# Decoder layer with routed experts: Silu on ScalarE in place of Tanh, and the low parts of the transposed hidden tile ahead of the weights' low parts

**Profile.** One profiled execution on the slowest core, in us unless ns is written; L12 is line 12 of the kernel. 1 busy time (PEld: TensorE's weight loads), 2 busy tenths in 40 slices (PEclk: granted clock), 3 DMA queues, 4 the chain that ended last, 5 costly groups with the idle time before them and its releaser, 6 DMA issues. The chain is left out here.

```text
span 2445.2 us, 33063 instructions
## 1 busy us (share of the span) xinstructions
PE 2136.6 (87%) x9378; PEld 1684.6 (69%) x9379; DVE 1860.5 (76%) x1893; ACT 1296.2 (53%) x1248; POOL 451.2 (18%) x374
## 2 busy tenths in 40 slices
PE   5868787975799999899999899999989999999980
PEld 2736466763587778787787778778867777888770
DVE  4576644456688797988878987898798898888895
ACT  2343523223556565656655655665566656555761
POOL 1000001006012211212211111311121222121313
PEclk8978788975799999999999999999999999999995
DMA  8222330357689798978987997998799998987997
GB/s 259 90 69 74 124 112 23 114 172 264 231 263 340 259 347 290 339 248 279 346 282 263 346 314 257 315 364 295 257 327 336 314 333 283 310 259 252 311 367 261
DMA packets 321005, 629.07 MB, mean 257 GB/s; under 512 B 26132, under 2 KB 37140, under 8 KB 320968
## 3 DMA queue, kind: packets, MB, share of 16 engines
q1 hardware_dynamic: 303128, 577.37, 68.3%
q0 software_dynamic: 15520, 47.01, 8.1%
q10 hardware_dynamic: 2320, 4.21, 0.5%
HBM read 587.16 MB, written 41.37 MB: 257 GB/s over the span
## 5 line engine op out<-in xcount | busy, mean ns | idle before, releaser
L1599 DVE TENSOR_TENSOR wlo<-rawB,whi 128x2048 fp32r<-128x2048 f32 x216 | 491.9, 2287 | 134.6 <-ACT whi L1042 134.2
L1599 DVE TENSOR_TENSOR wlo<-rawA,whi 128x2048 fp32r<-128x2048 f32 x219 | 498.6, 2287 | 86.1 <-ACT whi L1042 86.0
L2047 PE MATMUL bank<-whi,xTh 128*128 128x512 f32 x1152 | 459.9, 399 | 18.0 <-DVE wlo L1599 10.0
L1042 ACT ACTIVATE whi<-rawB 128x2048 fp32r<-128x2048 f32 x216 | 409.1, 1914 | 115.3 <-ACTq L1132 35.1
L1042 ACT ACTIVATE whi<-rawA 128x2048 fp32r<-128x2048 f32 x219 | 414.8, 1910 | 98.5 <-PE bank L2045 85.2
L2049 PE MATMUL bank<-whi,xTl 128*128 128x512 f32 x1152 | 452.9, 393 | 0.0
L2048 PE MATMUL bank<-wlo,xTh 128*128 128x512 f32 x1152 | 451.1, 392 | 0.0
L456 POOL DMA_INDIRECT acc_d<-y_sb,idx_s x52 | 97.9, 1883 | 1251.6 <-ACT y_sb L1173 1167.9
L2047 PE MATMUL bank<-whi,HTh 128*128 128x512 f32 x576 | 237.9, 413 | 39.0 <-DVE HTl L1681 39.0
L2047 PEld LDWEIGHTS bank<-whi,xTh 128*128 128x128 f32 x1152 | 216.9, 188 | 74.2 <-DVE wlo L1599 14.3
L2049 PEld LDWEIGHTS bank<-whi,xTl 128*128 128x128 f32 x1152 | 216.8, 188 | 50.0
(11 more groups left out here) (289 smaller groups left out, 3270.8 us busy)
## 6 DMA issues: line engine op xcount, KB each, us to landing
rawA<-in_expert_w_dram SPq DMA_DIRECT2D x219, 1024.0 KB, 7.7
rawB<-in_expert_w_dram SPq DMA_DIRECT2D x219, 1024.0 KB, 8.3
b1s<-in_expert_b_dram SPq DMA_DIRECT2D x148, 256.0 KB
rawA<-in_w_ada_dram SPq DMA_DIRECT2D x24, 1024.0 KB, 5.4
rawA<-in_w_in_dram SPq DMA_DIRECT2D x8, 512.0 KB, 6.1
rawA<-in_w_out_dram SPq DMA_DIRECT2D x4, 1024.0 KB, 6.2
T<-in_x_dram SPq DMA_DIRECT2D x16, 256.0 KB, 2.9
x_d<-T SPq DMA_DIRECT2D x16, 256.0 KB, 2.0
```

Of the source, the lines that this page charges most:

```text
L1042: A(unit_hi(v), src, ACT.Copy).then_inc(e_hi, 1)
L1599: V.tensor_tensor(unit_lo(v), (rawA if v % 6 < 3 else rawB)[:, v % 3, :], unit_hi(v).bitcast(f32), ALU.subtract).then_inc(e_lo, 1)
L2047: mm(dst, ah[:, k0 + k, :], wh, start=first, stop=False)
```

**Starting point.**

| | us |
|---|---|
| median of 3 runs | 2447.22 |
| lowest, highest | 2445.52, 2447.36 |
| profiled execution | 2446.87 |
| its span | 2445.2 |
| TensorE matmuls busy in the span | 2136.6 (87%) |
| VectorE busy | 1860.5 (76%) |
| ScalarE busy | 1296.2 (53%) |
| GpSimd busy | 451.2 (18%) |

**Reference program.**

```python
def clamped_swiglu_expert(xb, w1, b1, w2, b2):
    hgu = xb @ w1 + b1                       # w1: 1024 x 2048
    g, u = jnp.split(hgu, 2, axis=-1)
    g = jnp.minimum(g, SWIGLU_LIMIT)         # 7.0
    u = jnp.clip(u, -SWIGLU_LIMIT, SWIGLU_LIMIT)
    return ((u + 1.0) * (g * jax.nn.sigmoid(SWIGLU_ALPHA * g))) @ w2 + b2   # alpha 1.702, w2: 1024 x 1024
```

**Patch.** ScalarE computes silu(alpha g) = alpha g sigmoid(alpha g) in place of tanh(alpha g / 2). VectorE's combine of th and g is gone, u + 1 is multiplied by th itself, and the constant factor in the row weights is 1 / alpha in place of 0.5. One small Silu stands ahead of the loop over passes. ScalarE makes HTh of half 0 in turn 6, between hi of unit 9 and the second gate function, in place of turn 7. VectorE makes HTl of half 0 in turn 6, ahead of lo of unit 9, and lo of unit 10 in turn 8, after the second u chain; it is followed by HTl of half 1 and lo of unit 11.

```diff
--- before.py
+++ after.py
@@ -344,7 +344,7 @@
         e_g = sem("e_g")
         e_u = sem("e_u")
         e_th = sem("e_th")
-        e_gs = sem("e_gs")
+        e_tiny = sem("e_tiny")
         e_H = sem("e_H")
         e_htp = sem("e_htp")
         e_hth = sem("e_hth")
@@ -1121,12 +1121,25 @@
             act.sem_inc(e_fold, 6)
             x_hi(0, 0)
             x_hi(0, 1)
+            A(tiny[:, 1:2], mhalf[:, 0:1], ACT.Silu).then_inc(e_tiny, 1)
 
             def body(p, nb):
                 nbn = act.value_load(pass_tab[0:1, 1, ds(p + 1, 1)], min_val=0, max_val=2)
                 inc = 3 - nb
                 at = lambda i, blk: 2 * i + (blk + 1) * inc
                 blocks = range(nb)
+
+                def hidden_high(i):
+
+                    act.wait_ge(e_htp, 4 * p + at(i, 0))
+                    A(HTh[:, 4 * i:4 * i + 4, :], bk[6][:, :].rearrange("p (k s) -> p k s", s=P),
+                      ACT.Copy).then_inc(e_hth, inc)
+                    if nb == 2:
+                        act.wait_ge(e_htp, 4 * p + at(i, 1))
+                        A(HTb[:, 4 * i:4 * i + 4, 0:HB],
+                          bk[7][:, 256 * i:256 * i + 256].rearrange("p (k s) -> p k s", s=HB),
+                          ACT.Copy).then_inc(e_hth, inc)
+
                 if nb == 1:
                     act.wait_ge(e_fold, 6 * p + 6)
                     act.sem_inc(e_fold, 6)
@@ -1136,24 +1149,19 @@
                         fold_up(p, n, 2 * (n % 2) + 1, e_main, 8 * p + 2 * n + 2)
                     if v in (2, 6):
                         hi(p, v + 3)
+                        if v == 6:
+                            hidden_high(0)
                         i = (v - 2) // 4
                         for blk in blocks:
                             n = rows_of(blk)
                             act.wait_ge(e_g, 4 * p + at(i, blk))
-                            A(th[0:n, blk, :], g_sb[0:n, blk, :], ACT.Tanh, scale=ALPHA / 2).then_inc(e_th, inc)
+                            A(th[0:n, blk, :], g_sb[0:n, blk, :], ACT.Silu, scale=ALPHA).then_inc(e_th, inc)
                         continue
-                    if v in (7, 9):
-                        i = 0 if v == 7 else 1
-                        act.wait_ge(e_htp, 4 * p + at(i, 0))
-                        A(HTh[:, 4 * i:4 * i + 4, :], bk[6][:, :].rearrange("p (k s) -> p k s", s=P),
-                          ACT.Copy).then_inc(e_hth, inc)
-                        if nb == 2:
-                            act.wait_ge(e_htp, 4 * p + at(i, 1))
-                            A(HTb[:, 4 * i:4 * i + 4, 0:HB],
-                              bk[7][:, 256 * i:256 * i + 256].rearrange("p (k s) -> p k s", s=HB),
-                              ACT.Copy).then_inc(e_hth, inc)
                     if v == 8:
                         x_hi(p + 1, 0)
+                        hi(p, v + 3)
+                        hidden_high(1)
+                        continue
                     if v == 11:
                         y_out(p, 0, nb)
                         with act.If(nbn == 2):
@@ -1186,6 +1194,7 @@
                             body(p, 2)
                         with act.If(nb == 1):
                             body(p, 1)
+            act.wait_ge(e_tiny, 1)
             A(tiny[:, 1:2], mhalf[:, 0:1], ACT.Copy).then_inc(e_end, 1)
 
 
@@ -1536,7 +1545,7 @@
                 link(V.reciprocal(rsm[:, two], sm[:, two]))
                 link(V.tensor_tensor(w4[:, two, :], w4[:, two, :], rsm[:, two].rearrange("p (t a) -> p t a", a=1)
                                      .to_broadcast([P, 2, TOPK]), ALU.mult))
-                V.tensor_scalar(pair[:, n, 1].bitcast(f32), flat4(w4), 0.5, None, ALU.mult)
+                V.tensor_scalar(pair[:, n, 1].bitcast(f32), flat4(w4), 1.0 / ALPHA, None, ALU.mult)
                 V.scalar_tensor_tensor(loci[:, n], flat4(i8f), float(2 * PER), loci[:, n], ALU.mult, ALU.add)\
                  .then_inc(s_loc, 1)
                 if j:
@@ -1646,6 +1655,18 @@
                     V.tensor_tensor(y_sb[0:HB, 1, BANK * ch:BANK * ch + BANK], bk[2 * ch + 1][0:HB, :],
                                     fold[:, ch, :], ALU.add).then_inc(e_fsum, 1)
 
+                def hidden_low(i):
+
+                    dve.wait_ge(e_hth, 4 * p + at(i, 0))
+                    V.tensor_tensor(HTl[:, 4 * i:4 * i + 4, :], bk[6][:, :].rearrange("p (k s) -> p k s", s=P),
+                                    HTh[:, 4 * i:4 * i + 4, :].bitcast(f32), ALU.subtract).then_inc(e_htl, inc)
+                    if nb == 2:
+                        dve.wait_ge(e_hth, 4 * p + at(i, 1))
+                        V.tensor_tensor(HTb[:, 4 * i:4 * i + 4, HB:P],
+                                        bk[7][:, 256 * i:256 * i + 256].rearrange("p (k s) -> p k s", s=HB),
+                                        HTb[:, 4 * i:4 * i + 4, 0:HB].bitcast(f32), ALU.subtract)\
+                            .then_inc(e_htl, inc)
+
                 if nb == 1:
                     dve.wait_ge(e_fsum, 6 * p + 6)
                     dve.sem_inc(e_fsum, 6)
@@ -1658,12 +1679,6 @@
                             bias(2 * i, blk)
                             g = g_sb[0:rows_of(blk), blk, :]
                             V.tensor_scalar(g, g, LIMIT, None, ALU.min).then_inc(e_g, inc)
-                    if v in (3, 7):
-                        for blk in blocks:
-                            n = rows_of(blk)
-                            dve.wait_ge(e_th, 4 * p + at(i, blk))
-                            V.scalar_tensor_tensor(g_sb[0:n, blk, :], th[0:n, blk, :], 1.0, g_sb[0:n, blk, :],
-                                                   ALU.add, ALU.mult).then_inc(e_gs, inc)
                     if v in (4, 8):
                         i -= 1
                         for blk in blocks:
@@ -1672,20 +1687,11 @@
                             V.tensor_scalar(u_sb[0:n, blk, :], u_sb[0:n, blk, :], LIMIT, -LIMIT, ALU.min,
                                             ALU.max).then_inc(e_u, inc)
                             dve.wait_ge(e_u, 4 * p + at(i, blk))
-                            dve.wait_ge(e_gs, 4 * p + at(i, blk))
-                            V.scalar_tensor_tensor(u_sb[0:n, blk, :], u_sb[0:n, blk, :], 1.0, g_sb[0:n, blk, :],
+                            dve.wait_ge(e_th, 4 * p + at(i, blk))
+                            V.scalar_tensor_tensor(u_sb[0:n, blk, :], u_sb[0:n, blk, :], 1.0, th[0:n, blk, :],
                                                    ALU.add, ALU.mult).then_inc(e_H, inc)
-                    if v in (7, 9):
-                        i = 0 if v == 7 else 1
-                        dve.wait_ge(e_hth, 4 * p + at(i, 0))
-                        V.tensor_tensor(HTl[:, 4 * i:4 * i + 4, :], bk[6][:, :].rearrange("p (k s) -> p k s", s=P),
-                                        HTh[:, 4 * i:4 * i + 4, :].bitcast(f32), ALU.subtract).then_inc(e_htl, inc)
-                        if nb == 2:
-                            dve.wait_ge(e_hth, 4 * p + at(i, 1))
-                            V.tensor_tensor(HTb[:, 4 * i:4 * i + 4, HB:P],
-                                            bk[7][:, 256 * i:256 * i + 256].rearrange("p (k s) -> p k s", s=HB),
-                                            HTb[:, 4 * i:4 * i + 4, 0:HB].bitcast(f32), ALU.subtract)\
-                                .then_inc(e_htl, inc)
+                    if v == 6:
+                        hidden_low(0)
                     if v == 10:
                         x_lo(p + 1, 0)
                     if v == 11:
@@ -1696,6 +1702,11 @@
                         with dve.If(nbn < 2):
                             dve.wait_ge(e_xtl, 4 * p + 6)
                             dve.sem_inc(e_xtl, 2)
+                    if v == 7:
+                        continue
+                    if v == 8:
+                        lo(p, 10)
+                        hidden_low(1)
                     lo(p, v + 3)
                 if nb == 2:
                     y_sum(1)
```

**Effect.** New time over old: 0.9941, so faster.

The changed kernel takes 2432.78 us (median of 4 runs, 2431.59 to 2434.7) against 2447.29 us before (4 runs, the three above and one more): a ratio of 0.9941, 95% interval 0.9923 to 0.9958, so it is 14.5 us faster. The profiled execution took 2431.59 us, its span is 2429.9 us.

The account below looks back on a forecast made before the run. TensorE was taken to set the pace, with gaps in one-block passes; 38.1 us for HTl, 30 us of clock and about 20 us for u_sb made 88 us, discounted to 42 us: 2405 us, range 2375 to 2438 us.

Parts of the forecast that it names:

- That transfers would take some of the gain: Successive shorter single passes run into transfers, already 352 GB/s at share 1.04 from 1600 to 1640 us, and busy VectorE.
- 38.1 us for HTl: TensorE's waits for HTl in one-block passes, 19 places; HTl due about 2.3 to 3 us earlier, all 38.1 us counted.
- 30 us for the clock: Matmuls after an HTl gap run at 1.2 GHz for a unit, costing 1.6 us more; 19 places give 30 us.
- 20 us for u_sb: TensorE's waits for u_sb, 32.4 us in 28 places; about 20 us of them counted as saved.
- the sum of 88 us: 38.1 us for HTl, 30 us of clock and about 20 us for u_sb, before any discount.
- the discount to 42 us: A bit under half of the 88 us counted on, as transfers and VectorE limit successive single passes.
- The other side that was named: Unit 10's raw buffer refilled later, single passes wholly transfer-bound; 20 passes losing 0.5 us give 2457 us; chance slower 0.06.
- Tanh and Silu: ScalarE's gate function: Silu taken to last as long as Tanh, its table loaded once, ahead of the loop.

**Why the prediction was wrong.**

**What was foreseen: the kernel gets faster, by 42 us, to 2405 us.** It became faster by 14.5 us, to 2432.78 us. The direction held and so did the range of 2375 to 2438 us; the size is a third of the forecast.

**The main cause of the gain** is that VectorE has less to do ahead of what TensorE waits for: it makes HTl ahead of a low part of weights that is due later, the combine is gone, and the u chain (bias, clamp and product, which make u_sb) goes ahead of another low part. TensorE's wait for HTl fell from 38.1 to 11.2 us. In the 11 single-block passes that do not follow another single-block pass, a pass fell from 41.83 to 39.50 us, 25.6 us in all. With unit 10's low part alone put back ahead of the u chain, such a pass took 41.95 us and the kernel 2472.68 us, slower than before the change (2451.75 us on the same chip). Neither part gave the whole alone: with the new order and the combine kept, the kernel was as fast as before (ratio 0.9995, 0.998 to 1.001); with the combine removed and the old order it gained 7.6 us, and of that up to 5 us go with the clock, while TensorE's waits for HTl and u_sb came to 70.0 us against 70.5 us before.

**The main cause of the shortfall** is the transfers. The 9 single passes that follow another single one grew from 40.14 to 41.39 us, 11.2 us in all. With every weight transfer halved, in both kernels, the change was worth 36.4 us (2438.89 to 2402.46 us) in place of 14.5 us, and these passes fell from 39.77 to 38.36 us. That difference of 21.9 us is most of the 27.5 us that are missing from the 42 us. How it comes about is seen in one pair of single passes of the changed kernel (windows: length, busy us of PE, PEld, DVE, ACT, POOL, granted clock, DMA share, GB/s):

```profile
1320.80:1359.10 38.30, 35.52 (x161) 28.25 (x160) 32.98 (x27) 27.50 (x22) 12.47 (x7) 1.00 0.96 324
1359.10:1401.70 42.60, 36.58 (x169) 28.86 (x168) 37.91 (x29) 28.18 (x23) 10.10 (x7) 1.00 1.03 345
```

The first pass takes 38.3 us, and the weights for the second are late: the six raw buffers are the only reserve. In the second, ScalarE waits 5.30 us for a transfer into a raw buffer. HTh, which in the changed order too stands behind the high part of unit 9, is made after that:

```profile
1379.52 1.92 ACT L1042 ACTIVATE whi<-rawA 128x2048 fp32r<-128x2048 f32 x1 [5.30 <-DMA rawA<-in_expert_w_dram]
1382.28 1.91 ACT L1042 ACTIVATE whi<-rawB 128x2048 fp32r<-128x2048 f32 x1 [0.84 <-DMA rawB<-in_expert_w_dram]
1384.10 0.58 ACT L1135 ACTIVATE HTh<-bank 128x512 fp32r<-128x512 f32 x1
```

VectorE's queue passes the lateness on (3.51 us idle for the high part, with the bias and HTl behind it), and TensorE waits three times in this pass:

```profile
1381.47 2.29 DVE L1608 TENSOR_TENSOR wlo<-rawA,whi 128x2048 fp32r<-128x2048 f32 x1 [3.51 <-ACT whi L1042]
...
1384.82 0.68 DVE L1661 TENSOR_TENSOR HTl<-bank,HTh 128x512 fp32r<-128x512 f32 x1
```

```profile
1385.64 0.47 PE L2058 MATMUL bank<-whi,HTh 128*128 128x512 f32 x1 [2.76 <-DVE HTl L1661]
...
1389.67 0.66 PE L2074 MATMUL bank<-ident,u_sb 128*128 128x128 f32 x4 [1.03 <-DVE u_sb L1691]
...
1397.57 0.68 PE L2028 MATMUL bank<-ident,xg 64*128 64x64 f32 x8 [1.73 <-DVE xTl L1625]
```

With halved transfers the same two passes took 38.2 and 39.0 us, and ScalarE did not wait for weights in them. Three single passes in a row show the limit best: before they took 41.38, 38.99 and 41.45 us, after 38.49, 37.16 and 46.10 us, the same sum to 0.1 us. The other three in a row, the last ones of the stage, kept 3.6 us. That transfers would take some of the gain was foreseen; that they make single passes longer than before was not. Whether it is the transfers' rate as such, the time between refill and use, or the gathers and scatters by index beside them, was not separated.

**The steps that failed, term by term.**

- *38.1 us for HTl.* The sum took all of it. 26.9 us of it went (38.1 to 11.2 us); what is left stands in six passes that follow another single one. With halved transfers the wait fell from 37.6 us to nothing, so the mechanism was right.
- *30 us for the clock (1.6 us in each of 19 places).* This term was wrong. One gap was followed by matmuls at the 1.2 GHz level, and its cost was multiplied by all the gaps. The trace's clock records grant half speed for only 23.9 us from 640 to 2400 us before the change, 7 stretches, which can cost 12 us at most, and for 27.3 us after it. A gap of 1.96 us for HTl at 1357.59 us, in another pass of the kernel before, was followed by none. In the changed kernel the term was worth nothing. The clock did matter in other variants: with Silu alone half speed was granted for 13.7 us, with halved transfers for 27.3 us before and 17.1 us after the change.
- *20 us for u_sb.* It got 3.2 us longer. In the seven single passes behind a two-block pass and ahead of another single one, the wait of the first half went from 1.67 only to 1.53 us per pass: where the combine had stood, VectorE now waits for ScalarE's high part of unit 6. That of the second half went from 1.03 to 0.44 us. Two waits of 4.7 us in passes behind another single one, whose weights were late, took that back. With halved transfers the whole wait fell by 6.0 us (31.1 to 25.1 us).
- *A wait not in the sum.* Ahead of a two-block pass, the transposes of its second block wait for xTl, which VectorE makes behind HTl and two low parts of weights, in the kernel before behind HTl and one: 15.2 us. In the pass that starts at 726.3 us TensorE arrives there 3.4 us earlier in its pass than before, and xTl is ready only 1.8 us earlier. With xTl one turn earlier the kernel was 8.2 us faster, part of it by the clock.

With halved transfers the two waits, less the new one, give 37.6 + 6.0 - 15.6 = 28 us; 36.4 us was measured, and up to 5 us of the difference is the clock (27.3 to 17.1 us at half speed). So the sum of 88 us was too large by more than half ahead of any discount, and the discount to 42 us hid that.

**The other side that was named**, the later refill of unit 10's raw buffer, with single passes wholly bound by transfers, at 2457 us: single passes behind another one were held up by transfers, but they lost 11.2 us and the first ones gained 25.6 us, so the kernel got faster. Whether the later refill has a part in the loss stays open. With unit 10's low part made early the kernel was slower, not faster, for TensorE then waited 63.9 us for u_sb; ScalarE's wait for weights did fall, from 61.0 to 43.1 us.

**Tanh and Silu.** That Silu costs ScalarE no more than Tanh held: the gate function takes 0.63 us in both traces. The change adds one table load of 1.28 us, 5 us ahead of the first pass, and none between the passes.

**What to carry to other kernels.**

In an engine's fixed order, put what another engine waits for now ahead of what is due a turn later; then follow that engine's queue to the next operation someone waits for, since the gap moves there (here HTl, then u_sb, then xTl, then xTb). Before a gain per pass is multiplied by the number of passes, ask of each pass whether its input can arrive that fast: with a short ring of buffers the passes behind a slow one can use the gain, and the next ones pay. A cost seen behind one gap, such as a stretch at half clock, is counted over the stage, not multiplied by the gaps. And where two kernels differ by a few us, compare their granted clocks before the waits are made to explain it.

**What the runs showed of the hardware.**

With nothing but the hardware queue at work, the 16 DMA engines moved 387 GB/s, in the stretch from 1384 to 1398 us of the changed kernel; from 1366 to 1380 us, with gathers and a scatter by index in flight, they moved 261 GB/s. The queue lines give packets, MB and the share of 16 engines (first 1366 to 1380 us, then 1384 to 1398 us):

```profile
DMA packets 1585, 3.66 MB, mean 261 GB/s; under 512 B 121, under 2 KB 121, under 8 KB 1585
...
q1 hardware_dynamic: 1186, 2.34, 57.6%
q0 software_dynamic: 399, 1.31, 43.2%
```

```profile
DMA packets 2757, 5.41 MB, mean 387 GB/s; under 512 B 114, under 2 KB 114, under 8 KB 2757
...
q1 hardware_dynamic: 2757, 5.41, 104.9%
```

The queue shares add up to 100.8% and 104.9%, so the engines were counted as busy in both, and a share near 1 does not mean that the most is moved. ScalarE's 5.30 us wait for weights fell into the first stretch. Whether the indexed transfers cause the lower rate was not tried. The Trainium skill, "DMA: Bandwidth & Descriptors", section Bandwidth, gives 341 GB/s for a transfer of 1 MB and 425 GB/s for 16 MB with one core at work; the 387 GB/s of this trace, with transfers of 1 MB queued behind each other, lies between them.

TensorE's clock fell after some gaps and not after others. Behind the longest gap in the passes of the changed kernel, 4.70 us, matmuls started 0.43 us apart instead of 0.23, at the 1.2 GHz level (the granted clock is 0.89 over 1610 to 1625 us):

```profile
1615.66 0.66 PE L2074 MATMUL bank<-ident,u_sb 128*128 128x128 f32 x4 [4.70 <-DVE u_sb L1691]
...
1617.75 0.63 PE L2059 MATMUL bank<-wlo,xTh 128*128 128x512 f32 x1
1618.17 0.63 PE L2060 MATMUL bank<-whi,xTl 128*128 128x512 f32 x1
```

The 2.76 us gap at 1385.64 us left the clock at 1.00, while a shorter one of 2.56 us, at 1635.62 us of the kernel before, was followed by matmuls at half speed. So the length of the one gap does not decide. The Trainium skill, "TensorE: Matmul & The Clock Gate", section on the HAM clock gate, says that the clock follows how busy TensorE has recently been; these three gaps do not speak against that, but they do not test it.
